# One modulation span of a four-layer block: made by VectorE's multiply-adds in place of TensorE's units

### What does this kernel compute?

```python
for l in range(DEPTH):
    shift, scale, gate = jnp.split(sc @ w_ada[l] + b_ada[l], 3, axis=-1)
    shift_c, scale_c, gate_c = jnp.split(sc_ctx @ w_ada[l] + b_ada[l], 3, axis=-1)
    h_lat = rms_norm(x, norm_g[l]) * (1.0 + scale[:, None]) + shift[:, None]
    h_ctx = rms_norm(xc, norm_g[l]) * (1.0 + scale_c) + shift_c
    # projections of h, two kinds of attention, gates ...
    x = x + gate[:, None] * merge_groups(o_a, lat_a[3], o_b, lat_b[3], w_out[l])
    if l < DEPTH - 1:
        xc = xc + gate_c * merge_groups(oc_a, ctx_a[3], oc_b, ctx_b[3], w_out[l])
```

### What was edited?

The span (1, 1), the scale of layer 1, moves from `ADA_SPANS` to `MOD_SPANS`. Layer 0's output projection thus has no units (`ada` was 4, one quad of units per round) and 32 pieces instead; the string gives the number of pieces beside each of its 32 slots. The other spans are made where they were, as they were.

```diff
-ADA_SPANS = ((1, 1), (2, 0), (2, 1), (2, 2))
+ADA_SPANS = ((2, 0), (2, 1), (2, 2))
 ADA_QUADS = ADA_FIRST + 4 * len(ADA_SPANS)
-MOD_SPANS = ((0, 2), (1, 0), (3, 0), (3, 1))
+MOD_SPANS = ((0, 2), (1, 0), (1, 1), (3, 0), (3, 1))
...
-        linear("out", layer, 4, toks, "feat", "res", "X", ada=(4, 4, 0, 0)[layer], ahead=3,
-               mod="00000110110110111111121111111000" if layer == 2 else "")
+        linear("out", layer, 4, toks, "feat", "res", "X", ada=4 if layer == 1 else 0, ahead=3,
+               mod={0: "00011121121121110121121121121000", 2: "00000110110110111111121111111000"}.get(layer, ""))
```

### What does the profiler show before the change?

The page is one execution under the profiler, slowest core; times in us unless marked ns, Lnnn a source line. Parts: engine busy times, 40 slices in busy tenths (PEclk is TensorE's granted clock), DMA queues, the critical chain, the costliest instruction groups (busy, mean ns, idle before and its releaser), DMA issues.

```text
span 3010.0 us, 40407 instructions
## 1 busy us (share of the span) xinstructions
PE 2864.7 (95%) x16536; PEld 2350.7 (78%) x16536; DVE 1836.9 (61%) x2788; ACT 1026.8 (34%) x1514; POOL 109.3 (4%) x157
## 2 busy tenths in 40 slices
PE   6899999999998999999989999999999979999998
PEld 2588787786776888986877789767778777897898
DVE  3477677656435576455555577877576864538564
ACT  3223343225213233434332222334441232225463
POOL 0000000000000000000000000530000000004100
PEclk9899999999998999999989999999999989999999
DMA  9554343431455765433756755322434533322455
GB/s 405 218 179 160 130 154 134 167 104 66 174 176 184 276 222 188 161 127 124 278 196 227 258 211 192 105 98 104 171 120 166 176 115 119 102 92 92 145 185 168
DMA packets 143337, 501.90 MB, mean 167 GB/s; under 512 B 15792, under 2 KB 41136, under 8 KB 130608
## 3 DMA queue, kind: packets, MB, share of 16 engines
q1 hardware_dynamic: 133744, 489.65, 46.3%
q10 hardware_dynamic: 9408, 9.67, 0.9%
HBM read 484.05 MB, written 8.39 MB: 164 GB/s over the span
## 4 chain that ended last, share of the span: by engine, by line
PE 75%; DVE 7%; PEld 6%; issue 4%; DMA 4%; ACT 2%; POOL 1%; SPq 1%; PEldq 0%; DVEq 0%; ACTq 0%; POOLq 0%
PE products L1670 62%; PEld products L1670 5%; DMA w_raw<-w_slots 2%; PE turned L1901 2%; PE modulation L1766 2%; PE scores L1884 1%; DVE tmp L1215 1%; ACT w_high L732 1%; PE products L1864 1%; DVE w_low L1076 1%; DVE h_low L1243 1%; PEld turned L1901 1%; DMA mix_b<-ada_slots 1%; PE turned L1893 1%; PE scores L1893 1%
## 5 line engine op out<-in xcount | busy, mean ns | idle before, releaser
L1670 PE MATMUL products<-h_high,w_high 128*128 128x512 f32 (+1 forms) x3424 | 1250.5, 365 | 82.2 <-DVE h_low L1243 32.5
L1670 PE MATMUL products<-h_low,w_high 128*128 128x512 f32 (+1 forms) x3424 | 1192.0, 348 | 0.0
L1670 PE MATMUL products<-h_high,w_low 128*128 128x512 f32 (+1 forms) x3424 | 1191.5, 348 | 0.0
L1076 DVE TENSOR_TENSOR w_low<-w_raw,w_high 128x1024 fp32r<-128x1024 f32 x500 | 614.9, 1230 | 635.3 <-ACT w_high L732 632.1
L732 ACT CAST w_high<-w_raw 128x1024 fp32r<-128x1024 f32 x500 | 525.0, 1050 | 1332.1 <-PE products L1670 1182.7
L1670 PEld LDWEIGHTS products<-h_high,w_high 128*128 128x128 f32 x3424 | 660.5, 193 | 257.3 <-issue 125.7
L1670 PEld LDWEIGHTS products<-h_high,w_low 128*128 128x128 f32 x3424 | 660.3, 193 | 81.2
L1670 PEld LDWEIGHTS products<-h_low,w_high 128*128 128x128 f32 x3424 | 661.7, 193 | 79.1 <-issue 10.8
L1122 DVE SCALAR_TENSOR_TENSOR ada_w<-ada_w,cond_silu 128x1024 f32<-128x1024 f32 x240 | 298.9, 1288 | 1.0 <-DMA ada_w<-mod_slots 0.3
L1670 PE MATMUL products<-w_high,h_high 128*128 128x256 f32 x640 | 183.4, 287 | 3.1 <-DVE w_low L1076 2.6
L1670 PE MATMUL products<-w_high,h_low 128*128 128x256 f32 x640 | 181.1, 283 | 0.0
(11 more groups left out here) (232 smaller groups left out, 2706.0 us busy)
## 6 DMA issues: line engine op xcount, KB each, us to landing
w_raw<-w_slots SPq DMA_DIRECT2D x500, 512.0 KB, 3.6
ada_w<-ada_slots SPq DMA_DIRECT2D x74, 1024.0 KB, 7.8
ada_w<-mod_slots SPq DMA_DIRECT2D x128, 512.0 KB, 3.7
mix_b<-gate_slots SPq DMA_DIRECT2D x32, 512.0 KB, 4.0
mix_a<-gate_slots SPq DMA_DIRECT2D x32, 512.0 KB, 4.5
mix_a<-ada_slots SPq DMA_DIRECT2D x12, 1024.0 KB, 14.0
mix_b<-ada_slots SPq DMA_DIRECT2D x10, 1024.0 KB, 15.3
x_scratch<-x_residual ACTq DMA_DIRECT2D x3, 2048.0 KB, 7.9
```

The costliest lines, as they stand in the source:

```text
L1076: nc.vector.tensor_tensor(wlo[:, n % SPL, :], raw[:, n % RAW, :], whi[:, n % SPL, :].bitcast(F32), ALU.subtract).then_inc(low_done, 1)
L1670: ins = nc.tensor.matmul(o, a, b, start=first and q == 0, stop=last and q == 2, skip_group_check=skip)
```

### How long did it take before?

| | |
|---|---|
| time, median of 3 runs | 3006.2 us (3005.1 to 3009.3) |
| profiled execution, its own time | 3011.78 us, span 3010.0 us |
| TensorE matmul (PE) busy | 2864.7 us (95%) |
| VectorE (DVE) busy | 1836.9 us (61%) |
| ScalarE (ACT) busy | 1026.8 us (34%) |
| modulation units on TensorE (L1766) | 64 units in 512 matmul records, busy 61.6 us |
| multiply-adds of the pieces on VectorE (L1122) | x240, busy 298.9 us, 1288 ns each |

### What did the forecast say?

TensorE was taken to set the time, busy for all 184.80 us of layer 0's output projection. Its work shrinks by 12.3 us, stops add 8 us: -4.3 us, so 3001.9 us, between 2994.5 and 3008.

### What happened to the run time?

The edit hardly moved the run time (-0.17%).

| | before | after |
|---|---|---|
| time, median of 20 runs | 3008.72 us | 3002.77 us |
| ratio | 1 | 0.9983, 95% interval 0.9977 to 0.9989 |
| profiled span | 3010.0 us | 3001.3 us |
| TensorE matmul busy | 2864.7 us | 2852.5 us |
| VectorE busy | 1836.9 us | 1910.9 us |

The kernel became 0.17% faster (0.11% to 0.23%), about 5 us. The medians lie 5.95 us apart. Of the 8.7 us between the two profiled spans 3.9 us are there before the change acts: the attention's output begins to be split (L1658) at 743.7 us before and at 739.8 us after. The profiled execution of the kernel before took 3011.78 us, 3.1 us above the median of its 20 runs, and all four profiles of changed kernels in this text begin the split between 739.4 and 740.8 us; as there is one profile of the kernel before, whether this part is more than a difference between executions is not shown.

A forecast was written before the change was run, and what follows sets the result against it.

The forecast's parts named there:

- TensorE's lighter work: Layer 0's output projection: eight pairs of units leave TensorE, 15.5 us, less 3.2 us of new work, so 12.3 us gained.
- sums and columns: TensorE gains two blocks' partition sums, 1.07 us each, and one more set of column matmuls, no longer than the sums: 3.2 us.
- Late low parts: Layer 0's output projection: late low parts stop TensorE 8 us in all, mostly behind two-piece slots and at round ends.
- too much work for VectorE: Slots 8 to 27: VectorE needs 22.6 us per four slots against 21.8, about 4 us too much over five groups.
- the 82 us of the prediction: Layer 0's output projection: VectorE gains 64 multiply-adds of 1.280 us, 82 us.
- the slow rival: Kernel at say 3013 us, through stalls of about 14 us and a fallen clock of some 5 us; slower had chance 0.12.
- Transfers: Transfers of the kernel carry the same bytes; no term in the sum.
- VectorE might catch up: VectorE catches up as in layer 2's projection, losing only 1 to 2 us: about 2995 us; faster had chance 0.38.
- the bound of 0.2%: Whole kernel's change: faster by over 0.2% had chance 0.38, within 0.2% 0.50, slower 0.12.

### Why was the prediction right in size and partly wrong in its reason?

The main cause of the measured time: 16 units and one set of columns left TensorE, which was never idle in layer 0's output projection, and two partition sums and two sets of columns came; that is worth 13.9 us. VectorE's multiply-adds gave 7.4 us of it back, because it takes its work in order and in four places made too late the low part of the weights that TensorE needed next. With 60 of the 64 multiply-adds narrowed to 32 columns the stretch that holds the projection took 179.9 us, with the change as it is 187.3 us, and before 193.8 us.

**TensorE's lighter work.** The prediction put it at 12.3 us: eight pairs of units at 1.94 us each, less 3.2 us for sums and columns. The run with narrowed multiply-adds gave 13.9 us in the stretch and a ratio of 0.9957. The mechanism was right; the term was 1.6 us short. Part of that is the product behind each pair of units: in the trace before, the next one followed it 0.34 us later instead of 0.227 us, so that a pair cost 2.05 us.

```profile
853.61 0.50 PE L1670 MATMUL products<-h_high,w_high 128*128 128x512 f32 x1
853.95 0.40 PE L1670 MATMUL products<-h_low,w_high 128*128 128x512 f32 x1
```

That makes 0.9 us over eight pairs; the set of columns, 0.8 us where it was taken as 1.07, makes 0.3 us. The rest, about 0.4 us, is not traced to one place.

**Late low parts.** The prediction said that VectorE would stop TensorE for 8 us. The trace after shows stops of 0.76, 2.19, 1.92 and 0.53 us beyond the usual step, 5.4 us, and about 0.4 us in the products that follow them, 5.8 us in all. The places were forecast too: behind two pieces beside an evacuation, and at the ends of rounds. The 8 us came near the measured loss of 7.4 us only because a fallen clock, which the sum did not have, added 1.6 us (below).

**The reason given for it, too much work for VectorE, failed.** The prediction added record lengths, 22.6 us of work for four slots of weights of 21.8 us, and laid half of the loss to that and to the density of the pieces. One input was a miscount: beside slots 8 to 27 (counted from 0) it had 26 pieces, and the string of the change has 25, 5.0 for four slots. By the same record lengths that is 22.1 us, 1.5 us too much over five groups instead of 4. Nor did VectorE gain the 82 us of the prediction: its busy time rose by 74.0 us, from 1836.9 to 1910.9 us. The run that only placed the same 32 pieces otherwise had no stop at all: TensorE was busy 172.00 us of 172.00, VectorE 143.78 us, and the kernel took 0.9959 of the time before. VectorE's records also overlap a little. Four multiply-adds and the low part behind them started 4.96 us apart (778.66 to 783.62 us), 1.24 us each against records of 1.280; four evacuations took 1.69 us (787.34 to 789.03 us), not 1.92. The trace before had shown it: in layer 2's projection 42 multiply-adds kept VectorE busy 52.0 us, 1.238 us each, beside the mean record of 1.280. By such steps four slots with 5.0 pieces need about 21.1 us (4.6 of low parts at 1.14, 1.7 of evacuations, 2.4 of square and sum, 12.4 of multiply-adds), which fits. The loss was one of order, not of capacity.

**The clock.** The prediction kept a fallen clock for the slow rival alone. It fell once here: after stops of 0.76 and 2.19 us, between 784 and 793 us, where TensorE was busy 6.38 us of nine, the granted clock was 0.57 from 793 to 797 us. Eight steps took 3.40 us against 1.81, seven of them 0.427 us each instead of 0.227, the 1.2 GHz level; that cost 1.6 us. The same dip stood behind the same stops with the transfers taken out, and was missing at this place in the two runs without stops. That the two stops made it is thus likely, but not shown: the stop of 1.92 us at 821 us had no dip behind it, and with the pieces placed otherwise a dip of the same size stood at 741.8 us, 1.5 us behind a wait of 2.07 us for the attention's low part that all five traces have, within 0.01 us as long, and that was followed by a dip in this one alone. The Trainium skill, "TensorE: Matmul & The Clock Gate", section "Wait — 56ns, not 53.3ns?", gives 426.7 ns from start to start for 512 columns at 1.2 GHz; the trace agrees, 0.427 us.

The loss of the stretch thus adds up: 5.4 + 0.4 + 1.6 = 7.4 us, beside 187.3 - 179.9 = 7.4 us measured. Delays of 0.13 us and less at the ends of rounds make 0.4 us in the one trace and 0.5 us in the other, so the sum stays as it is.

**Transfers.** The prediction said that they carry the same bytes and left them out of the sum. In the stretch that holds. ScalarE waited 34.7 us for weights after the change, since the queue issues in order and stood 98.4 us, 26 times, until a multiply-add had freed a piece's buffer. Yet with 30 of the 32 pieces' transfers gone the stretch was 186.9 us, and with them all and narrow multiply-adds 179.9 us. ScalarE has slack; its late start cost TensorE nothing there that shows.

**The rivals.** The prediction said that VectorE might catch up, as in layer 2's projection, which would give 2995 us. With the pieces placed otherwise that is what was measured, 2994.04 us, and the stretch of 181.6 us, less the 1.6 us of the dip at its start, is within 0.1 us of that with narrowed multiply-adds, 179.9 us: nothing of the loss was left. It was thus a matter of the pattern. A slower kernel would have needed losses of 14 us and more clock; the loss measured was 7.4 us.

**Luck in the number.** The forecast of 3001.9 us lies 0.9 us from the measured 3002.77 us, closer than its parts. It started from a median of 3006.2 us of three runs, where 20 runs gave 3008.72 us, and it forecast a gain of 4.3 us where the medians gave 5.95 us; the two errors went against each other. The range of the ratio, 0.11% to 0.23%, also reaches over the bound of 0.2% that the chances were given for.

What stays open: the whole kernel's gain (5 us by the ratio) is 1.5 us less than the stretch's gain in one execution (6.5 us). The interval of the ratio (3.3 to 6.9 us) holds both. The traces point to a place: from the first token sum of the next norm (L1715) to the first token sum for layer 1's queries (L1843) it took 54.5 us before, 55.7 us with the change, 56.2 us with the pieces placed otherwise, 55.6 us with the narrowed multiply-adds and 54.3 us with the transfers taken out. So 1 to 2 us may be lost there to the transfers; but each is one execution, the granted clock of that part was lower in two of the longer ones (0.75 and 0.76 beside 0.81 before), and it was not tested.

### What carries over to other kernels?

Work taken off the engine that is never idle is worth its start-to-start time. Giving it to an engine that is then 80% to 84% busy (141.78 of 177 us, 143.78 of 172) costs nothing only if that engine's order still serves the first one in time: look for the places where added work meets an evacuation ahead of the next operand, and spread it there before counting percentages. Judge a full engine by the steps between starts, not by the sum of its records. Two short stops close together can cost more than their length, if the granted clock falls behind them (here 1.6 us beside 3.0 us of stops).

### What was not expected of the hardware?

Two multiply-adds of 128 x 1024, with records of 1.280 us each, took 2.48 us together, with the records overlapping; at full load such an overlap can decide whether the work fits (21.1 us by steps, 22.1 us by records, for 21.8 us). The first multiply of a block, a tensor by a scalar without the sum, took 0.750 us for the same 128 x 1024 elements where the multiply-add took 1.280 us. The group of VectorE in the run with narrowed multiply-adds, 750 to 921 us (count, then busy us and mean ns, then idle before):

```profile
L1121 DVE TENSOR_SCALAR ada_w<-ada_w,cond_silu 128x1024 f32<-128x1024 f32 x4 | 2.8, 750 | 5.1 <-PE modulation L1822 5.1
```

And 85 GB/s of transfers more or less (188 against 103 GB/s) changed the stretch by 0.4 us.
